# Half of the first projection between the modulation weights, a small row table for seven blocks, and the last two LN1 tiles in the expert stage

## The chip, the cores and the metric

The kernel runs on one core of one Trainium2 chip. The metric is the device time of one execution in microseconds (us); what is compared is the median of several timed runs. A core has five engines that run side by side, each with its own list of instructions: TensorE (PE: matmuls, with PEld for its weight loads), VectorE (DVE), ScalarE (ACT), GpSimd (POOL) and SyncE (SP, which here only issues DMA transfers). They wait for each other by semaphores. Sixteen DMA engines, shared by all queues, move data between device memory and the on-chip memory. TensorE writes its products into eight PSUM banks; the other engines read them from there.

## The reference

One inference step of one encoder layer, in float32, on 512 prompt rows and 32 sample rows of width 1024. Cut to what matters:

```python
sh1, sc1, gt1, sh2, sc2, gt2 = split(silu(c) @ ada_w + ada_b)     # modulation, one row for prompt, one for sample
h = x * (1 + sc1) + sh1
gq, gk, gv, gr, ga, sq, sk, sv = split(h @ w_in)                  # first projection
mix = concat(gated_linear_attention(...), window_attention(...)) @ w_o
x = layer_norm(ALPHA * x + gt1 * mix, ln1_g, ln1_b)
h2 = x * (1 + sc2) + sh2
# experts: best of 4 groups, then the best 2 of its 8 experts, each a gated MLP of width 256
y = sum over the two picked experts of weight * ((silu(h2 @ w_gate[e]) * (h2 @ w_up[e])) @ w_down[e])
x = layer_norm(ALPHA * x + gt2 * y, ln2_g, ln2_b)
```

## The kernel before, in words

**Front.** Weights come in units of 1 MB into a ring of places (list `units`, SP's loop at L469; a unit whose place was used before waits until that use is over, `freed`). The first eight are the modulation weights `ada` of the pairs p = 0, 2, 1, 3 (`LEAD`), two units each; then come the units of the input projection: gq, gk, sq0, sq1, kv, gv0, gv1, gr0, gr1. `ada(p, bank)` (L1035) multiplies silu(c) with one pair's weights: 8 small matmuls for the bias and 64 for the weights, which leave two rows in each of four 32-row strips of a PSUM bank. VectorE copies the four strips into `modst` (`mod_evac`, L1595), four matmuls turn two pairs into columns (L1074), and VectorE makes shift and scale out of them (L1605, L1606): pairs 0 and 2 give the k-blocks 0 to 3 of h's shift and scale, pairs 1 and 3 the blocks 4 to 7.

The projection runs in three products of rounded operands: every float32 matrix is split into a high part and a low remainder, and high x high, high x low and low x high are added (`PARTS`). ScalarE makes the high part of h for each k-block (L791, L792; `hH`), VectorE the low part (L1618; `hL`); for weights it is `high_unit` on ScalarE (L800) and `low_unit` on VectorE (L1625). `proj_t(tb, ...)` (L1083) then computes one block of 128 output columns (16 for block 0, ga) for all 544 rows, in two token halves of 272, over 8 k-blocks and three parts: 48 matmuls. Block 0 is ga, 1 and 2 are gq, 3 and 4 gk. ga is what the gate chain (z, L1115, then VectorE, ScalarE and VectorE again) starts from.

**Middle.** Attention and gated linear attention (GLA) follow, then the output projection (L1358) tile by tile, the first LayerNorm with residual on VectorE (`residual`, `modulated`), the modulated rows h2 (stored to device memory for the gathers), and the router's logits (`route`). In the GLA stage TensorE also does the six further modulation pairs; ScalarE copies their strips with four linked copies each (`evac_mod`, L915 to L920). The turn of a GLA tile (`gla_turn`, L1338) waits for that copy and for the gated product of VectorE (L1800), as both use bank 5.

**Expert stage.** All rows go through the experts in blocks of up to 64 row pairs; 36 blocks (`BLOCKS`) are always run. Which rows a block holds is computed on the chip: VectorE turns the router's picks into ranks and block numbers, two one-hot tables are multiplied on TensorE (rank_hot x block_hot, 40 matmuls, L1439) and give, for each place of each of 52 blocks, the row to gather (`srci`); 40 more (L1447) give the weights, one more (L1497) the order in which the experts' weights are to be loaded (`ordi`). The first seven blocks hold fixed experts (the last seven), each at most one block; only from the eighth on does the order matter. GpSimd gathers each block's rows by an indirect DMA (L703) two blocks ahead; TensorE turns them (L1457), multiplies with gate and up (L1471), turns the hidden rows (L1479) and multiplies with down (L1490); VectorE weights the rows and GpSimd scatters them.

The expert weights (3 x 1 MB each) stream through five places for gate and up and seven for down. SP issues them in the written order `ORDER` (loop at L510), each with its wait: the first two places are the ring's, places 2 to 4 lie in `late_w`, over the memory of the earlier stages, and wait for (pe_y, NT), (h2_ready, NP) and (x_norm, NT): for place 4 that is the last normalised row tile. From expert 5 on a load waits until the place's former user has had its gate and up products (`gate_up_free`); the sixth expert's gate waits for block 0. Seven down matrices have places of their own.

**LN1's g and b.** The rows x, after the first LayerNorm's statistics, are still to be scaled by g and shifted by b for the last residual. For tiles 0 to 2 VectorE does so in its turn; for tile 3 (`x_scale(NP - 1)`, L1887, `x_shift(NP - 1)`, L1993) and the sample tile (L2009, L2010) inside the router's chain. ScalarE then multiplies by ALPHA (`scale_x`). The g and b of the second LayerNorm are broadcast in the expert stage by TensorE from a small tile `crow` (`LN2_AT`, blocks 12, 14, 16, 18) and copied by ScalarE.

The wait list before the first block stands in two engines: TensorE at L1494 and VectorE at L2061:

```python
            pe.wait_ge(tbl_ready, 1)
            pe.wait_ge(wsl_ready, 2)
            pe.wait_ge(tbl_ready, 2)
            pe.matmul(bank[4][0:2, 0:E], ecol[:, 0:1].to_broadcast([E, 2]), neg_jump[0:E, :], start=True, stop=True).then_inc(pe_wtb, 1)
            turn_x(0, 16, None)
```

## Time and profile before

| | us |
|---|---|
| median of 3 timed runs (lowest, highest) | 653.65 (653.55, 653.93) |
| the profiled execution | 651.25 |
| its span, first to last instruction | 649.5 |

| engine | busy us | share of the span |
|---|---|---|
| TensorE matmuls | 562.1 | 87% |
| VectorE | 321.5 | 50% |
| ScalarE | 150.3 | 23% |
| GpSimd | 127.3 | 20% |

The mean granted TensorE clock is 0.936. The core moves 167.42 MB by DMA, 162.63 MB of it read from device memory; of the 16 DMA engines' span the SyncE queue's transfers take 62.2%. The shares are means over stages with different limits: TensorE has the larger part of the chain of waits up to about 480 us, the loads of expert weights have it from there to 598, and VectorE and TensorE share the last 50 us. Busy time of TensorE is modelled at its ends and is no measure of its speed. In the rows below, times are microseconds from the first instruction.

### The profile page before, as it was taken

The page shows a single profiled execution, that of the slowest core. Times are in us where ns is not written, and L with a number is a line of the kernel's source. Part 1 is how long each engine was busy: PE and PEld are TensorE (multiplying, and loading weights), DVE is VectorE, ACT ScalarE, POOL GpSimd, SP SyncE. Part 2 cuts the span into 40 slices and gives each one's busy share as a digit, 9 for nine tenths or more (in the row PEclk, how much of TensorE's full clock was granted, in tenths as well). Part 3 has the DMA queues.
Part 4 walks back from the last instruction along what each step waited for, and adds up shares of the span by engine and source line. Part 5 has one row for each costly group of instructions (what it writes and reads, how often), then busy time and mean ns, then how long its engine had stood idle before and what let it go on. Part 6 is the DMA issues. An engine that isn't in the chain of part 4 may idle for free.

```text
span 649.5 us, 11449 instructions
## 1 busy us (share of the span) xinstructions
PE 562.1 (87%) x4698; PEld 361.0 (56%) x4698; DVE 321.5 (50%) x602; ACT 150.3 (23%) x396; POOL 127.3 (20%) x163
## 2 busy tenths in 40 slices
PE   2769999999999788999953799999999999978790
PEld 1539899967777564455542565555555555534220
DVE  2382437066662671596588534343434443433265
ACT  0542423133546453011120100001111000000131
POOL 6000000010001113000011223333333333322122
PEclk9869999989999997999975699999999999999895
DMA  8993242000301999942199799999999999998253
GB/s 293 374 272 88 86 101 75 2 17 1 130 2 56 387 354 288 356 180 86 36 382 379 294 389 409 410 412 411 411 407 410 408 411 409 412 411 339 83 212 129
DMA packets 68461, 167.42 MB, mean 258 GB/s; under 512 B 21404, under 2 KB 25364, under 8 KB 64308
## 3 DMA queue, kind: packets, MB, share of 16 engines
q1 hardware_dynamic: 58004, 150.81, 62.2%
q0 software_dynamic: 7712, 13.05, 5.7%
q10 hardware_dynamic: 2688, 2.77, 1.2%
q8 instruction: 39, 0.64, 0.4%
q14 instruction: 18, 0.15, 0.1%
HBM read 162.63 MB, written 14.45 MB: 273 GB/s over the span
## 4 chain that ended last, share of the span: by engine, by line
PE 56%; SPq 15%; DVE 11%; DMA 9%; ACT 5%; issue 4%; DVEq 0%; ACTq 0%
SPq L497 13%; PE bank L1471 11%; PE bank L1358 9%; PE bank L1097 9%; PE bank L1490 5%; PE bank L1183 5%; DMA ring<-in_moe_w_up_dram 3%; DMA ring<-in_ada_w_dram 3%; DMA x_tok<-in_x_sample_dram 2%; PE bank L1051 2%; PE bank L1165 2%; PE bank L1457 1%; PE bank L1209 1%; PE bank L1243 1%; DVE x_tok L2107 1%
## 5 line engine op out<-in xcount | busy, mean ns | idle before, releaser
L1471 PE MATMUL bank<-late_w,xT 128*64 128x256 f32 x672 | 80.1, 389 | 4.6 <-DMA late_w<-in_moe_w_up_dram 4.6
L2035 DVE COPY xT<-bank 128x512 f32<-128x512 f32 x38 | 26.3, 691 | 105.5 <-PE bank L1457 105.5
L1471 PEld LDWEIGHTS bank<-late_w,xT 128*64 128x64 f32 x672 | 48.6, 135 | 39.7 <-issue 8.4
L1471 PE MATMUL bank<-ring,xT 128*64 128x256 f32 x480 | 58.5, 395 | 6.5 <-DVE xT L2035 3.3
L703 POOL DMA_INDIRECT xg<-h_scratch,srci x38 | 39.3, 1034 | 113.7 <-PE bank L1457 94.1
L710 POOL DMA_INDIRECT expert_rows<-ye,dsti x36 | 45.4, 1261 | 64.6 <-DVE ye L2059 64.6
L980 ACT ACTIVATE sgl<-bank 128x128 f32<-128x128 f32 x36 | 10.0, 278 | 196.7 <-PE bank L1471 196.7
L1471 PEld LDWEIGHTS bank<-ring,xT 128*64 128x64 f32 x480 | 35.0, 137 | 32.4 <-issue 10.5
L2059 DVE TENSOR_TENSOR ye<-bank,S 128x512 f32<-128x512 f32 x36 | 24.9, 692 | 36.8 <-issue 34.5
L1097 PE MATMUL bank<-h_high,ring_r 128*128 128x272 f32 (+2 forms) x224 | 32.4, 293 | 0.0
L1183 PE MATMUL bank<-ring_r,h_high 128*128 128x512 f32 x112 | 31.3, 421 | 0.0
L1051 PE MATMUL bank<-ring,csT 128*2 128x128 f32 x704 | 28.3, 317 | 3.2 <-DMA ring<-in_ada_w_dram 1.6
L1358 PE MATMUL bank<-ring,areaA 128*128 128x512 f32 x64 | 31.0, 641 | 0.0
L1490 PE MATMUL bank<-late_w,hT 128*64 128x512 f32 x128 | 31.0, 605 | 0.0
L1097 PEld LDWEIGHTS bank<-h_high,ring_r 128*128 128x128 f32 x224 | 29.8, 188 | 1.0 <-issue 0.2
L1358 PE MATMUL bank<-ring,areaB 128*128 128x512 f32 x64 | 28.1, 592 | 0.0
L2051 DVE SCALAR_TENSOR_TENSOR S<-S,wsl 128x512 f32<-128x512 f32 x36 | 27.1, 752 | 1.3
L1051 PEld LDWEIGHTS bank<-ring,csT 128*2 128x2 f32 x704 | 18.9, 95 | 11.6 <-issue 5.1
L1457 PE MATMUL bank<-ident,xg 128*128 128x128 f32 x152 | 25.1, 288 | 0.0
L1183 PEld LDWEIGHTS bank<-ring_r,h_high 128*128 128x128 f32 x112 | 21.1, 197 | 6.0 <-issue 1.6
L1625 DVE TENSOR_TENSOR ring_r<-ring,ring_r 128x2048 fp32r<-128x2048 f32 x6 | 13.6, 2286 | 17.2 <-ACT ring_r L800 17.2
L1457 PEld LDWEIGHTS bank<-ident,xg 128*128 128x128 f32 x152 | 21.5, 208 | 0.5 <-issue 0.4
(381 smaller groups left out, 888.5 us busy)
## 6 DMA issues: line engine op xcount, KB each, us to landing
ring<-in_ada_w_dram SPq DMA_DIRECT2D x22, 1024.0 KB, 10.9
late_w<-in_moe_w_gate_dram SPq DMA_DIRECT2D x18, 1024.0 KB, 19.4
late_w<-in_moe_w_up_dram SPq DMA_DIRECT2D x18, 1024.0 KB, 22.0
ring<-in_moe_w_gate_dram SPq DMA_DIRECT2D x14, 1024.0 KB, 18.4
ring<-in_moe_w_up_dram SPq DMA_DIRECT2D x14, 1024.0 KB, 21.6
late_w<-in_moe_w_down_dram SPq DMA_DIRECT2D x14, 1024.0 KB, 21.7
ring<-in_moe_w_down_dram SPq DMA_DIRECT2D x10, 1024.0 KB, 22.7
ring<-in_w_in_dram SPq DMA_DIRECT2D x7, 1024.0 KB, 5.4
```

Source lines behind the costliest of these rows:

```text
L497: sp.dma_start(dst, expert_src(e, r)).then_inc(w_gu[k] if r < 2 else w_dn[k], 16)
L703: pool.indirect_dma_start(out=xg[:, a, :], out_offset=None, in_=h2_d[:, :], in_offset=bass.IndirectOffsetOnAxis(ap=srci[:, BLOCKS[b][1]:BL ...
L710: pool.indirect_dma_start(out=yb_d[:, :], out_offset=bass.IndirectOffsetOnAxis(ap=dsti[:, BLOCKS[b][1]:BLOCKS[b][1] + 1], axis=0), in_=ye[ ...
L1051: mm = pe.matmul(bank[bk][32 * t:32 * t + 2, 0:P], cs3[:, :, k], w[2 * k // KD][:, k % (KD // 2), t * P:(t + 1) * P], start=False, stop=(k ...
L1097: mm = pe.matmul(bank[bk + tb % 2][0:m, 0:ts.stop - ts.start], w[pw][:, k, cs], hHL[ph][:, k, ts], start=(ph + pw == 0 and k == 0), stop=( ...
L1183: mm = pe.matmul(bank[3 + m % 2][0:r, :], hHL[ph][:, half * KD // 2 + k, tok(j)], w[pw][:, k, :], start=(half == 0 and ph + pw == 0 and k ...
L1358: mm = pe.matmul(bank[1 + 2 * (j % 2) + half][0:r, :], mix, v[:, kk, half * 512:(half + 1) * 512], start=(k == 0), stop=(k == KD - 1))
L1457: mm = pe.transpose(bank[a][:, k * P:(k + 1) * P], xg[:, a, :].rearrange("p (n k) -> p k n", k=4)[:, k, :], ident[:, :])
L1471: mm = pe.matmul(bank[2 + a][f * C:(f + 1) * C, 0:2 * P], x, w[:, kk, f, :, :], start=(kk == 0), stop=(kk == KD - 1))
L1490: mm = pe.matmul(bank[5 + a][c * C:(c + 1) * C, :], hT2[:, a, f * C:(f + 1) * C], w[:, f, c * HALF:(c + 1) * HALF], start=(f == 0), stop=( ...
L2035: dve.tensor_copy(xT[:, a, :, :], bank[a][:, :].rearrange("p (k n) -> p k n", k=4)).then_inc(xe_ev, 1)
L2051: dve.scalar_tensor_tensor(f, gtw[:, 1, :], wsl[:, 1, c:c + 1], f, ALU.mult, ALU.add).then_inc(y_part, 1)
```

## The change

Four edits go together.

1. Front: the unit gq is loaded after the second pair, ahead of the pairs p1 and p3 (places and counts follow). The products of blocks 0, 1, 2 (ga, gq) over k = 0..3 are done between the modulation pairs, in six PSUM banks of their own, and those over k = 4..7 behind them. ScalarE's high part and VectorE's low part of gq move between the two halves of h. The bias matmuls of `ada` fill all 32 rows of a strip, so that one copy of 98 partitions evacuates a pair (on VectorE in the front, on ScalarE in the GLA stage), and a memset of GpSimd falls away.
2. A small table of the seven leading blocks (lead_hot, 7 columns) is made ahead of the full one and gives the rows of the first seven gathers (`srce`). The full table's 40 matmuls stand around the first turn, the weight table and the order behind block 0's gate and up products; VectorE's parts move along.
3. LN1's g and b for the last two tiles are broadcast from `crow` in blocks 20, 22, 24, 26 and applied there by VectorE; ScalarE's multiplication follows in block 27.
4. SP's wait for place 4 is for tile 2's normalised rows and the last variance, and expert 5's gate and up stand ahead of expert 6's down.

```diff
-    for p in LEAD:
+    WIN_UNITS = ["gq", "gk", "sq0", "sq1", "kv", "gv0", "gv1", "gr0", "gr1"]
+    for i, p in enumerate(LEAD):
+        if i == 2:
+            units.append((WIN_UNITS[0], 0))
         units += [("ada", 2 * p), ("ada", 2 * p + 1)]
-    PLACE = [n % NR1 if n < NTURN else TURN[(n - NTURN) % NR1] for n in range(N0 + 1)]
+    PLACE = [0, 1, 2, 4, 3, 0, 1, 2, 4] + [4, 0, 1, 2, 3, 4, 0, 1]
...
+        LEAD_BANK = [(3, 0), (4, 0), (7, 0), (0, P)]
+        T_BANKS = [(1, 5), (2, 6), (3, 4)] + [(1 + tb % 2, 5 + tb % 2) for tb in range(3, 10)]
...
-        ORDER = [(R, 2)] + FIRST + [(e, r) for e in (3, 4) for r in range(3)] + [(R + 1, 2)]
+        ORDER = [(R, 2)] + FIRST + [(e, r) for e in (3, 4) for r in range(3)] + [(5, 0), (5, 1), (R + 1, 2)]
...
-                        sp.wait_ge(*((pe_y, NT), (h2_ready, NP), (x_norm, NT))[p - 2])
+                        sp.wait_ge(*((pe_y, NT), (h2_ready, NP), (x_norm, NP - 1))[p - 2])
+                        if p == 4:
+                            sp.wait_ge(v_ready, NT)
...
-            link(pool.memset(modst[:, 0:4 * P], 0.0))
...
+            pool.dma_start(crow[2 * KD:3 * KD, :], ln1_g[0, :].rearrange("(k p) -> k p", p=P)).then_inc(s_ln2, 16)
+            pool.dma_start(crow[3 * KD:4 * KD, :], ln1_b[0, :].rearrange("(k p) -> k p", p=P)).then_inc(s_ln2, 16)
...
-                    in_offset=bass.IndirectOffsetOnAxis(ap=srci[:, BLOCKS[b][1]:BLOCKS[b][1] + 1], axis=0),
+                    in_offset=bass.IndirectOffsetOnAxis(ap=srce[:, b:b + 1] if b < NS else srci[:, BLOCKS[b][1]:BLOCKS[b][1] + 1], axis=0),
...
-            pool.wait_ge(ov_ready, 1)
-            pairs = pool.value_load(ovi[0:1, 0:1], min_val=0, max_val=NOV // 2)
             for e in range(NB + 2):
                 if e < NB:
+                    if e + 2 == NS:
+                        pool.wait_ge(tbl_ready, 3)
...
-                for t in range(4):
-                    ev = act.activation(modst[32 * t:32 * t + 2, p * P:(p + 1) * P],
-                                        bank[5][32 * t:32 * t + 2, 0:P], ACT.Copy)
-                    ev.then_inc(ada_ev, 1) if t == 3 else link(ev)
+                act.activation(modst[:, p * P:(p + 1) * P], bank[5][0:98, 0:P], ACT.Copy).then_inc(ada_ev, 1)
...
+                if e == LN1_AT[3] + 1:
+                    scale_x(NP - 1)
+                    scale_x(NP)
...
+            ada(LEAD[1], *LEAD_BANK[1])
+            columns(1)
+            pe.wait_ge(s_misc, 16 * 7)
+            for ph, pw in PARTS:
+                part(*LEADING[0], ph, pw, early_k)
+            ada(LEAD[2], *LEAD_BANK[2])
+            pe.wait_ge(iw_h, 1)
+            for block in LEADING[1:]:
+                part(*block, 0, 0, early_k)
+            pe.wait_ge(sc_ready, 1)
+            ada(LEAD[3], *LEAD_BANK[3])
+            pe.wait_ge(iw_l, 1)
+            part(*LEADING[1], 0, 1, early_k)
+            columns(3)
+            part(*LEADING[2], 0, 1, early_k)
+            for block in LEADING[1:]:
+                part(*block, 1, 0, early_k)
+            for ph, pw in PARTS:
+                for block in LEADING:
+                    mm = part(*block, ph, pw, late_k)
+                    if ph == 1:
+                        mm.then_inc(pe_t, 1)
...
             pe.wait_ge(hot_ready, 1)
+            pe.wait_ge(gt2_ev, 2)
             for k in range(2):
+                for j in range(NT):
+                    i = k * NT + j
+                    for half in range(2):
+                        mm = pe.matmul(bank[3][half * C:(half + 1) * C, 0:NS], rank_hot[0:ROWS[j], i, :], lead_hot[0:ROWS[j], i, :],
+                                       start=(i == 0), stop=(i == 2 * NT - 1))
+            mm.then_inc(pe_tbl, 1)
...
-            pe.wait_ge(tbl_ready, 1)
-            pe.wait_ge(wsl_ready, 2)
-            pe.wait_ge(tbl_ready, 2)
+            pe.wait_ge(hot_ready, 2)
+            full_table(0)
             turn_x(0, 16, None)
+            full_table(1).then_inc(pe_tbl, 1)
             for e in range(NB + 1):
                 if e < NB:
                     gate_up(e % 2, gu_slot(e), 32 * (BLOCKS[e][0] // R + 1), e + 1, e - 1 if e >= 2 else None)
+                if e == 1:
+                    pe.wait_ge(wsl_ready, 3)
...
+                if e == 0:
+                    weight_table()
+                    expert_order()
...
+                if e in LN1_AT:
+                    q = LN1_AT.index(e)
+                    if q == 0:
+                        pe.wait_ge(ln2_ev, 4)
+                    else:
+                        pe.wait_ge(x_norm, NP - 1 + q)
+                    for c in range(4):
+                        row = 2 * KD + q % 2 * KD + q // 2 * 4 + c
+                        mm = pe.matmul(bank[7][:, c * P:(c + 1) * P], ident[0:4 * KD, row:row + 1].to_broadcast([4 * KD, P]),
                                        crow[:, :], start=True, stop=True)
                     mm.then_inc(ln2_ready, 1)
...
+            link(dve.scalar_tensor_tensor(pick(4), pick(2), float(C), pick(0), ALU.mult, ALU.add))
+            link(dve.tensor_tensor(lead_hot, tile_over(iof[:, E - NS:E], NS), wide(4, NS), ALU.is_equal))
+            dve.tensor_tensor(lead_hot, lead_hot, token_of[:, :, 0:NS], ALU.mult).then_inc(hot_ready, 1)
...
             link(dve.tensor_tensor(held3, hots, tile_over(code, E), ALU.mult))
+            dve.wait_ge(pe_tbl, 1)
+            link(dve.tensor_scalar(small[:, 0:NS], bank[3][:, 0:NS], 2.0, halfc[:, 0:1], ALU.mult, ALU.add))
+            link(dve.tensor_scalar(small[:, NS:2 * NS], small[:, 0:NS], 2.0 * KSTEP, -2.0 * KSTEP, ALU.is_ge, ALU.mult))
+            dve.tensor_tensor(srce[:, :], small[:, 0:NS], small[:, NS:2 * NS], ALU.add).then_inc(tbl_ready, 1)
...
-            x_shift(NP - 1)
-            dve.wait_ge(pe_tbl, 1)
...
-            x_scale(NP)
-            x_shift(NP)
...
+                if e in LN1_AT:
+                    q = LN1_AT.index(e)
+                    c = slice(q // 2 * 512, q // 2 * 512 + 512)
+                    dve.wait_ge(ln2_ready, 4 + q + 1)
+                    dve.wait_ge(x_norm, NP - 1 + q)
+                    for j in (NP - 1, NP):
+                        x = x_tok[0:ROWS[j], j, c]
+                        op = dve.tensor_tensor(x, x, bank[7][0:ROWS[j], :], (ALU.mult, ALU.add)[q % 2])
+                    op.then_inc(x_norm, 1)
```

## Rows read from the trace of the kernel before

**Rows 1.** Chain of waits, 20 to 63 us: start, length (us), what.
```profile
25.19 10.46 DMA ring<-in_ada_w_dram
...
38.90 0.62 PE bank L1074 x4
...
39.75 0.18 DVE shsc L1606
...
44.15 18.75 PE bank L1097 x137
```

**Rows 2.** Windows: length, busy us by engine, clock, DMA share, GB/s.
```profile
324.00:358.00 34.00, 16.48 (x224) 12.55 (x217) 30.44 (x85) 5.11 (x11) 5.29 (x9) 0.65 1.00 373
358.00:364.00 6.00, 3.83 (x36) 3.08 (x34) 5.29 (x14) 1.06 (x1) 2.58 (x2) 0.50 0.32 99
...
384.00:598.00 214.00, 206.44 (x1478) 112.53 (x1474) 88.42 (x163) 19.29 (x68) 74.27 (x65) 1.00 1.02 408
```

**Rows 3.** Chain of waits, 353 us to the end of the weights.
```profile
353.78 2.91 PE bank L1439 x40
...
365.65 5.17 PE bank L1471 x32
...
576.58 21.69 DMA ring<-in_moe_w_up_dram
```

**Rows 4.** Timeline, 22 to 52 us: start, busy us, engine, line.
```profile
22.87 0.40 PE L1045 MATMUL bank<-adab,ident 24*2 24x128 f32 x8
...
23.20 1.93 PE L1051 MATMUL bank<-ring,csT 128*2 128x128 f32 x64
...
28.49 0.31 ACT L787 ACTIVATE areaC_r<-wga 128x128 fp32r<-128x128 f32 x1 [5.23 <-DMA S<-in_state_gla_dram]
...
34.99 0.72 DVE L1618 TENSOR_TENSOR h_low<-areaA,h_high 128x544 fp32r<-128x544 f32 x1
...
43.70 0.40 ACT L792 ACTIVATE h_high<-areaA,shsc 128x32 fp32r<-128x32 f32 x1
...
46.17 1.84 PE L1097 MATMUL bank<-h_low,areaC_r 128*16 128x272 f32 x8
...
50.78 2.16 PE L1097 MATMUL bank<-h_high,ring_r 128*128 128x272 f32 x16
```

**Rows 5.** Windows of the clock (the third number from the end).
```profile
44.10:47.70 3.60, 3.55 (x16) 2.27 (x17) 3.53 (x8) 3.60 (x2) 0.54 (x1) 0.50 1.06 224
47.70:62.70 15.00, 15.00 (x123) 14.28 (x120) 4.25 (x2) 1.35 (x4) 2.11 (x1) 1.00 0.38 100
353.80:361.00 7.20, 6.71 (x80) 6.05 (x80) 6.45 (x20) 1.06 (x1) 2.33 (x2) 0.50 0.68 270
```

**Rows 6.** Timeline, 245 to 249 us, GLA stage.
```profile
245.97 1.15 ACT L918 ACTIVATE modrt<-bank 2x128 f32<-2x128 f32 x4
...
247.10 0.69 DVE L1800 TENSOR_TENSOR areaC<-areaC 128x512 f32<-128x512 f32 x1
...
247.89 0.63 PE L1338 MATMUL bank<-ident,areaC 128*128 128x128 f32 x4 [2.43 <-ACT modrt L918]
```

**Rows 7.** Timeline, 337 to 363 us, router to first block.
```profile
337.46 2.40 SPq L497 DMA_DIRECT2D late_w<-in_moe_w_down_dram  x1
...
346.91 0.82 DVE L1955 TENSOR_TENSOR skT<-seat,pk 128x640 f32<-128x640 f32 x1
...
357.27 0.21 DVE L1997 TENSOR_TENSOR srci<-ent,modrt 128x52 int32<-128x52 f32 x1
...
358.36 1.11 POOL L703 DMA_INDIRECT xg<-h_scratch,srci  x1 [11.38 <-DVE modrt L2000]
...
361.62 0.37 SPq L497 DMA_DIRECT2D late_w<-in_moe_w_gate_dram  x1
...
362.13 1.13 PE L1457 MATMUL bank<-ident,xg 128*128 128x128 f32 x4
```

**Rows 8.** The gathers' line: issue to landing of all 38.
```profile
DMA to landing us min/median/max: 2.9/6.6/7.9
```

251 lines of the change are left out of this document (131 added, 120 removed).

## The prediction

> **What bounds the kernel now.** I read the chain of waits first, then windows for the share of the DMA engines and for the clock, then the timeline of the two stretches that the diff edits, then the landing times of the gathers. The profiled execution took 651.25 us (span 649.5); the median of the three timed runs is 653.65, 2.4 above it. The sum is made on the profiled execution's times, and the difference it gives is taken off the median. A measurement of this kernel can tell about 0.2% (1.3 us) from no change.
>
> Three stretches matter. In the front, the chain goes through the modulation weights until 35.65, then the scale columns (read at 39.93), then 18.75 us of projection matmuls that end at 62.90 [rows 1]. From 324 us on, expert weights flow; the DMA engines' share is 1.00 until 358, 0.32 from 358 to 364, and 1.02 from 384 to 598 [rows 2]. The chain's last long piece is one up matrix landing at 576.58 + 21.69 = 598.3 [rows 3]. So the expert stage ends when the DMA engines have moved everything: up to 598 only two things shorten the time, an earlier start at 324 (everything ahead of it moved up) and less idle time in the gap of 358 to 364. That the first expert block starts earlier on TensorE is worth nothing by itself.
>
> **The front.** Before, TensorE did the modulation pairs p0, p2, p1, p3 and then the blocks ga, gq0, gq1 of the projection in one piece. After, the weights of gq come ahead of p1 and p3, and the half k = 0..3 of the three blocks is done between the pairs. The work is the same; its place changes. On the old times:
> - p2 ends at 23.20 + 1.93 = 25.13 [rows 4], as before. Its evacuation becomes one instruction for four, some 0.9 us less, but that is hidden: ScalarE waits for the small loads until 28.49 [rows 4] before it makes the first high part, in either kernel. The dropped memset on GpSimd at the very start is hidden by the same wait. Without that cover the two would give some 1.5.
> - ga, k = 0..3: VectorE's low part of k = 3 ends at 34.99 + 0.72 = 35.71 [rows 4]. Of its 24 products TensorE has 20 left at 33.3, when the high parts are there: 4.6 us at the lower clock level of 1.2 GHz (1.84 for 8 [rows 4]), so 37.9; at the upper one, 2.4 GHz, VectorE's 35.71 comes last, so some 36.2. I take 37.4, with the level rising on the way, and the upper level from p1 on: the nearest row, the same products standing as close, has 0.50 of the clock in 44.1 to 47.7 and 1.00 behind it [rows 5].
> - p1 (landed by then), 0.40 + 1.93 = 2.33 [rows 4]: 39.75. High products of gq, k = 0..3: 16 in 2.16 [rows 4]: 41.9. p3, whose weights come one unit (some 2.6 us) later than the 35.65 of before: 2.33: 44.25. Eight more products, half of 2.16: 1.05; then the columns, 0.62 [rows 1]: 45.9, and the scale at 46.25. Before it was 39.93. This is the price of the edit: the second half of h starts 6.3 us later.
> - ScalarE makes its four high parts in (43.70 + 0.40) - 39.93 = 4.2 [rows 1, 4]: 50.45. TensorE meanwhile does the 24 early products that are left, to 49.05, and then waits for about 1 us in pieces. After 50.45 there remain some 69 of the late 72, at 0.13 each: 59.4. That end was 62.90.
>
> Gain 3.5, less 0.1 for the pieces: **3.4**. gk's load now waits for p3 (issued at 44.3, some 5 us to land); ScalarE wants it at 50.5, so that is covered by 1 us; without cover it would cost what it is late. The bounds: if the level stays low over these products and p1, as it did over the small table products of 353.8 to 361 (6.71 us busy in 7.2, at 0.50 all through [rows 5]), p1 ends 2.65 us later, and the gain is 0.75. If no time is lost at the low level, 4.5. I take the row of the same shape.
>
> **One evacuation for four in the GLA stage.** Six times ScalarE saves three copies of 0.29 us. The listing gives TensorE's turn at 247.89 to that line, 2.43 us idle. But ScalarE's four copies end at 245.97 + 1.15 = 247.12, and VectorE's gated product at 247.10 + 0.69 = 247.79, 0.1 ahead of the turn [rows 6]: VectorE came last, and its input does not pass through the copies. Some tenths at the other five: **0.3** (0 to 0.9).
>
> **Expert weights and the small table.** Before, the three loads for slot 4 waited for the last normalised row and went at 361.62 [rows 7]; the eleven ahead had drained at 358. The gap's idle time is 6 x (1 - 0.32) = 4.1 us [rows 2]. After, the wait is for things done by 332, and SyncE issues slot 4 right behind the load of 337.46 + 2.40 [rows 7]. Three pieces of 1.05 MB at 408 GB/s [rows 2] are 7.7, the first gathers that now lie in this stretch 0.6: the queue drains at 366.3. The next loads, (5,0) and (5,1), wait for the end of block 0's gate and up products, so that end decides:
> - rank_hot ends at 346.91 + 0.82 = 347.73 [rows 7]. Three short VectorE operations on 10 to 70 elements, about 0.2 each with the hand-over: 348.5. Forty table products: 2.91 with 52 columns [rows 3]; with 7 columns not more, as a narrower product has the same weight to load: 351.4. VectorE runs its chain up to the held codes in that time (2.5). Three short operations: 352.05, where it was 357.27 + 0.21 = 357.48 [rows 7]. The gather follows 0.88 later as before [rows 7]: 352.95.
> - Its landing is what the trace does not show directly. The first gather of before met idle engines; this one meets the weights. All 38: 2.9 / 6.6 / 7.9 us [rows 8]. The median was in the saturated stretch, so 6.6: 359.55.
> - The full block table's VectorE part, whose end released the products of 353.78 [rows 3], now ends 2.1 later, at 355.8; its first 20 products at 357.3, ahead of the landing. Then four transposes 1.13 [rows 7], 20 products 1.45 (VectorE's copy beside them), 362.05; the 32 gate and up products 5.17 [rows 3]: **367.2**, before 370.82.
> - From an issue to a full queue I take 1.2 us (bounds 0.5 and 2, from what of the gap is left behind the issue at 361.62 [rows 2, 7]): flow again at 368.4. Idle 2.1 where it was 4.1: **2.0** gained. The gather at 7.9 gives 0.7. At 2.9 the products of the full table come last, 2.3 us sooner than above: the gap closes and 4.1 is gained.
>
> The weight table (about 3 us of TensorE) and the order now stand behind block 0, so block 1 is only some 2.3 us earlier. (6,0) and (7,0) wait for blocks 1 and 2; by then five pieces (12.8 us and the gathers) keep the queue busy until 382.4, when what block 2 frees begins to arrive, so this is just covered. If not, it costs up to 1.
>
> How the gather shares with the weights is worth a rule: the Trainium skill, DMA: Bandwidth & Descriptors, section Queues, rings and completion order, says that each engine takes turns between the queues that have work, a packet at a time. By it the gather does not stand behind all of SyncE's queue; the 7.9 us maximum agrees, and the sum stays.
>
> **LN1 of the last two tiles.** It frees some 3.7 us of VectorE behind the table, already in the steps above. In blocks 20 to 26 it adds four times 16 matmul pieces of broadcast (as the four for LN2) and 1.4 us of VectorE, where the engines wait for weights: nothing.
>
> Sum: 3.4 + 0.3 + 2.0 = **5.7 us**; 653.65 - 5.7 = **648.0** (profiled: 645.5).
>
> **The rivals.**
> 1. The clock stays low over the early products until p1: front 0.75, in all 3.1, 650.6. For: 353.8 to 361. Against: 44.1 to 47.7.
> 2. The gap only moves: (7,0) or (5,0) waits as long as slot 4 did. Front and evacuation alone, 3.7: 649.9. For: TensorE's block 2 is only 2.3 earlier. Against: five pieces stand queued.
> 3. The gather lands at once: 2.1 more, 645.9. Against: saturated engines.
> 4. Slower: TensorE stays at the low level (0.50) far into the late products, as its waits for h break up the work. Each microsecond of work that the sum has at the upper level then takes two. The point is 5.7 us of such work; if 8 are done so (p1, p3 and the early products of gq are 8.9), the loss is 8, and the time is 656.0. For: at 44.1 the level was 0.50, behind waits for h [rows 5]. Against: from 33.3 to 49 no wait is foreseen.
> 5. The gather stands behind all queued weights after all: it lands at 366.3, block 0 ends at about 373.5, idle 8.4 for 4.1; 3.7 - 4.3: 654.3, no change. Against: 7.9.
>
> **How the numbers follow.** Forecast 0.51 (its own range 646.3 to 649.7), rival 1 0.14, rival 2 0.15, rival 3 0.09, rival 4 0.07, rival 5 0.04. The range for 8 in 10 leaves out rivals 4 and 5, part of 3 and the slow edge of 1: 645.0 to 651.5. Faster: the first four cases with 0.04 taken off for their tails, 0.85; same: rival 5 and 0.03 of the tails, 0.07; slower: 0.08.
>
> **What would show it.** In the profile after: the scale columns near 46 and the first gate product (z) near 59.4; the granted clock at 1.00 from p1 on; the first gather issued 5.4 us sooner against the start of the expert loads and landing in 6 to 7 us; DMA idle of about 2 us ahead of (5,0), none later. Wrong, if the projection ends later than 62, if the gather lands late, or if a second gap opens ahead of (7,0).

## The result, and the profile after

Three timed executions of the changed kernel took 645.22 us in the median (642.81 to 646.62), of the kernel before 653.65: 8.4 us less, ratio 0.9858, 95% interval 0.981 to 0.9905. The forecast was 648.0, 5.7 less, with 645.0 to 651.5 as its range. In three later comparisons the ratio was 0.9905 (0.9874 to 0.9936), 0.9878 (0.9836 to 0.992) and 0.9907 (0.9873 to 0.9941). Taken together, 25 executions of the changed kernel have a mean of 647.2 and 69 of the kernel before 654.3 (standard errors 0.5 and 0.3). Executions more than 1.5% above the fastest of their kernel in the same comparison are left out of the means unless it is said otherwise: one of the kernel before, three of weights_early, one each of gq_later_timed and gq_later_more, none of the changed kernel. So the change is worth 7.1 us, with 1.1 to either side: the direction was right, and by this mean the size a fifth too small.

The profiled executions show much less: 646.62 after, 651.25 before, 4.6 us. What that is about comes with the first experiments. First the stretches that the prediction named. The chain of waits of the changed kernel, 22 to 58 us (start, length, what), against [rows 1]:

```profile
24.20 1.90 PE bank L1064 x64
...
28.64 0.71 ACT h_high L813
...
31.72 3.85 PE bank L1103 x21
35.58 0.35 PE bank L1058 x8
35.93 1.86 PE bank L1064 x64
37.79 2.21 PE bank L1103 x16
40.00 0.35 PE bank L1058 x8
40.35 1.86 PE bank L1064 x64
42.21 1.20 PE bank L1103 x8
...
48.40 8.81 PE bank L1103 x69
```

The reader sees the new order: early products of ga (L1103 at 31.72), pair p1 (L1064), early high products of gq, p3, and the late products from 48.40, which end at 57.21; z begins at 57.14, before at 62.83. Windows of the front (length, busy time by engine, granted clock, share of the DMA engines, GB/s), first of the kernel before:

```profile
27.00:37.00 10.00, 8.08 (x141) 4.18 (x144) 7.35 (x19) 4.35 (x9) 0.00 (x0) 0.51 1.07 374
...
40.90:47.70 6.80, 4.78 (x19) 2.58 (x20) 6.36 (x13) 6.80 (x9) 0.54 (x1) 0.50 0.98 199
```

Then of the changed kernel:

```profile
30.90:34.30 3.40, 2.80 (x13) 1.66 (x13) 3.30 (x8) 2.57 (x3) 0.00 (x0) 0.52 1.06 390
...
37.00:58.00 21.00, 19.99 (x232) 17.66 (x220) 8.85 (x18) 8.07 (x16) 2.65 (x1) 1.00 0.87 181
...
60.70:64.10 3.40, 3.40 (x20) 3.40 (x20) 3.40 (x2) 0.00 (x0) 0.00 (x0) 0.61 0.42 155
```

The clock was at the lower of its two levels for 3.4 us in the front (before for 10.2 and once more for 6.8), then at the upper one from p1 to the end of the late products; a stretch behind z, 3.4 us long, came in its place. The expert stage, against [rows 2] (windows), and the chain around the first gather, against [rows 7, 8]:

```profile
319.90:362.00 42.10, 22.81 (x284) 16.94 (x278) 32.88 (x98) 4.65 (x10) 8.83 (x12) 0.64 1.00 371
362.00:366.00 4.00, 4.00 (x50) 2.94 (x47) 2.04 (x8) 1.56 (x2) 0.62 (x1) 1.00 0.58 174
366.00:592.10 226.10, 223.21 (x1612) 124.00 (x1610) 98.93 (x183) 22.20 (x74) 76.01 (x68) 1.00 1.02 408
```

```profile
349.23 6.83 DMA xg<-h_scratch,srce
...
356.11 1.13 PE bank L1509 x4
357.24 1.42 PE bank L1486 x20
358.66 5.27 PE bank L1523 x32
```

The gap has shrunk from 4.1 us of idle time to 4 x (1 - 0.58) = 1.7. From the first expert load, issued at 319.85, to the last landing at 592.1 it is 272.3 us, where it was 598.3 - 323.4 = 274.9. The gather was issued 29.4 behind the first expert load instead of 35.0.

### The profile page after: what moved, and what is told of

Its sections match the earlier page's. It is cut to its first block, busy times and chain, and to the rows that moved or that the text cites. A ratio compares the mean times of both kernels' runs of the same rounds, so it can differ in the third digit from the quotient of the medians.

```text
span 644.9 us, 11580 instructions
## 1 busy us (share of the span) xinstructions
PE 568.9 (88%) x4770; PEld 369.4 (57%) x4770; DVE 319.6 (50%) x600; ACT 145.7 (23%) x378; POOL 126.8 (20%) x164
## 3 DMA queue, kind: packets, MB, share of 16 engines
q1 hardware_dynamic: 58004, 150.81, 62.8%
## 4 chain that ended last, share of the span: by engine, by line
PE 63%; SPq 10%; DVE 10%; DMA 8%; ACT 5%; issue 4%; DVEq 0%; ACTq 0%; POOLq 0%
PE bank L1523 14%; PE bank L1396 9%; SPq L505 9%; PE bank L1542 7%; PE bank L1140 6%; PE bank L1221 5%; DMA ring<-in_moe_w_up_dram 3%; PE bank L1103 2%; PE bank L1064 2%; PE bank L1509 2%; PE bank L1203 2%; DMA x_tok<-in_x_sample_dram 2%; DMA ring<-in_ada_w_dram 1%; DMA xg<-h_scratch,srce 1%; PE bank L1247 1%
## 5 line engine op out<-in xcount | busy, mean ns | idle before, releaser
L1523 PEld LDWEIGHTS bank<-ring,xT 128*64 128x64 f32 x480 | 34.3, 138 | 28.8 <-issue 6.5
L714 POOL DMA_INDIRECT xg<-h_scratch,srci x31 | 31.6, 1020 | 82.3 <-PE bank L1509 82.3
L1221 PE MATMUL bank<-ring_r,h_high 128*128 128x512 f32 x112 | 29.8, 405 | 0.0
L1064 PE MATMUL bank<-ring,csT 128*2 128x128 f32 x704 | 25.1, 297 | 3.0 <-DMA ring<-in_ada_w_dram 1.6
L1140 PE MATMUL bank<-h_high,ring_r 128*128 128x272 f32 (+2 forms) x160 | 24.6, 302 | 0.0
L1064 PEld LDWEIGHTS bank<-ring,csT 128*2 128x2 f32 x704 | 18.6, 91 | 7.9 <-issue 4.3
L1140 PEld LDWEIGHTS bank<-h_high,ring_r 128*128 128x128 f32 x160 | 22.2, 193 | 0.9 <-issue 0.2
```

The source lines that it names most:

```text
L714: pool.indirect_dma_start(out=xg[:, a, :], out_offset=None, in_=h2_d[:, :], in_offset=bass.IndirectOffsetOnAxis(ap=srce[:, b:b + 1] if b < ...
L1064: mm = pe.matmul(bank[bk][32 * t:32 * t + 2, at:at + P], cs3[:, :, k], w[2 * k // KD][:, k % (KD // 2), t * P:(t + 1) * P], start=False, s ...
L1140: mm = pe.matmul(bank[bk][0:P, 0:ts.stop - ts.start], w[pw][:, k, cs], hHL[ph][:, k, ts], start=(ph + pw == 0 and k == 0), stop=(ph == 1 a ...
L1221: mm = pe.matmul(bank[3 + m % 2][0:r, :], hHL[ph][:, half * KD // 2 + k, tok(j)], w[pw][:, k, :], start=(half == 0 and ph + pw == 0 and k ...
L1523: mm = pe.matmul(bank[2 + a][f * C:(f + 1) * C, 0:2 * P], x, w[:, kk, f, :, :], start=(kk == 0), stop=(kk == KD - 1))
```

## The experiments

Times of single points in the profiles of all kernels, in us: ScalarE released by the small loads; z; the first expert load; from there to the last landing; from there to the end.

memset_back, gq_later, place4_late, no_small_table and four_copies have one execution each (640.6 to 648.5 us), which is too few to compare times, so only lengths of stretches are read from them.

| kernel | small loads | z | first expert load | to last landing | to end |
|---|---|---|---|---|---|
| before | 28.49 | 62.83 | 323.36 | 274.9 | 51.2 |
| before_again | 28.31 | 61.92 | 322.19 | 274.4 | 51.1 |
| after | 27.03 | 57.14 | 319.85 | 272.3 | 52.8 |
| after_again | 26.93 | 58.40 | 322.71 | 271.9 | 51.3 |
| after_third | 26.90 | 58.35 | 324.70 | 273.1 | 51.4 |
| after_fourth | 26.99 | 58.45 | 319.92 | 271.9 | 52.8 |
| front_only | 26.53 | 57.25 | 317.98 | 274.5 | 51.3 |
| expert_only | 28.35 | 64.05 | 325.74 | 271.9 | 53.0 |
| memset_back | 26.83 | 57.95 | 322.56 | 272.1 | 51.2 |
| gq_later | 28.21 | 58.93 | 317.21 | 272.2 | 49.5 |
| gq_later_timed | 28.09 | 59.23 | 320.81 | 272.1 | 50.8 |
| gq_later_more | 28.04 | 58.97 | 323.32 | 271.8 | 51.3 |
| place4_late | 26.44 | 57.20 | 319.94 | 274.5 | 51.2 |
| no_small_table | 26.47 | 57.23 | 317.43 | 278.3 | 51.0 |
| four_copies | 26.75 | 57.35 | 316.07 | 273.4 | 51.1 |
| weights_early | 26.64 | 57.07 | 317.48 | 271.2 | 51.5 |
| weights_early_more | 26.94 | 57.62 | 320.12 | 272.3 | 51.7 |
| gq_later_weights_early | 28.16 | 58.89 | 322.81 | 271.0 | 51.2 |

**The scatter: both kernels again** (no edit).

before_again: 

> The kernel before once more, for a second profile and for the scatter. Theory (the place of the short stretches at the lower TensorE clock differs from execution to execution, each of 3.4 us that falls on busy matmuls costing 1.7 us): times of 651 to 654, and the stretch behind 135 and the one of 250 to 257 shift, come or go, while the front's (27 to 48) stays at 0.50. Rival (the first profile is the odd one and the timed runs differ from it in something else, a slower transfer for instance): the same low stretches in the same places, and another stage that is 2.4 us longer.

after_again: 

> The changed kernel once more. Theory: the change is worth 5.5 to 7 us (3.5 to 4.5 of the front that reach the expert stage, 2.4 of the gap, and the rest by fewer low-clock stretches), so 646.7 to 648.2 on the scale of a before of 653.65, with single executions 1.7 or 3.4 us to either side by where low stretches fall. Rival 1: the profile's difference of 4.6 us is the true one: 649. Rival 2: the timed difference of 8.4 is: 645.2, and the profile then shows a third gain besides front and gap.

after_third: 

> The changed kernel beside these, for their comparison and to narrow its own interval. Theory (path: 5.3 from the front, 2.6 from the gap): 7 to 8.5 us below the kernel before. Rival (the sum of the forecast): 5 to 6.5 below it.

after_fourth: 

> The changed kernel as the yardstick of this call: 645.5 to 647.5, 7 to 8 us below the kernel before. Rival: 5 to 6.5 below it.

The kernel before took 649.47 to 659.02 us, with mean granted clocks of 0.936 and 0.922 at these two ends; a line through the 66 of its executions whose clock is recorded has 3.1 us for each 10 us more at the lower level. The two profiled ones, 651.25 and 649.47 at 0.936, lie below their kernel's mean (654.3 at 0.929); the four of the changed kernel (646.4 to 650.9) do not (647.2 at 0.940). So the difference of two single profiles, 4.6, is too small for a reason of its own: they are no fair pair. The profile of before_again, windows at its low stretches in the front:

```profile
30.00:36.00 6.00, 4.91 (x88) 2.55 (x92) 5.85 (x14) 2.66 (x6) 0.00 (x0) 0.50 1.07 370
...
40.00:46.80 6.80, 4.62 (x20) 2.48 (x21) 6.21 (x13) 6.80 (x10) 0.39 (x1) 0.52 1.04 207
```

The two low stretches of the front are there again, in nearly the same places, the first some 3 us shorter; the one at 136 of the first profile is not, and another is at 214. In three of the four profiles of the changed kernel the low stretch ahead of p1 is twice as long as in the first, and z comes 1.2 to 1.3 later:

```profile
30.30:37.10 6.80, 5.73 (x30) 3.14 (x30) 6.40 (x11) 3.23 (x5) 0.00 (x0) 0.51 0.97 356
37.20:58.00 20.80, 19.79 (x258) 17.77 (x258) 8.78 (x17) 7.12 (x13) 2.65 (x1) 1.00 0.81 160
61.10:67.90 6.80, 6.80 (x29) 6.03 (x28) 4.18 (x4) 0.00 (x0) 0.00 (x0) 0.52 0.36 131
```

That is after_again. A low stretch behind z takes part of z's gain back. From z to the second group of 64 products on `h_sample` (L1134 before, L1172 after) it is 43.7 us where the clock stays at the upper level (before and before_again among others), 45.2 with a low stretch of 3.4 us behind z (after, after_fourth) and 46.7 to 46.8 with one of 6.8 (after_again, after_third).

It follows: the theory of before_again holds for the places of the short stretches; its times, 651 to 654, do not, as the twelve ran from 649.5 to 658.5. The medians of the changed kernel lay 7.1, 9.2 and 8.1 us below the kernel before in the three later comparisons (646.77, 645.81 and 647.8; the last just above what after_fourth expected), so a difference of 4.6, rival 1 of after_again, is out. The sum of the forecast, the rival of after_third and after_fourth, lies just outside the 6.0 to 8.2 of all executions together; the ratios of the single comparisons (6.1 to 8.0 us, each with 2 to 3 to either side) do not exclude it.

**Each half alone.**

```diff
 front_only (the kernel before with edit 1; the expert stage as before)
-    for p in LEAD:
+    for i, p in enumerate(LEAD):
+        if i == 2:
+            units.append((WIN_UNITS[0], 0))
 expert_only (the changed kernel without edit 1)
-        ORDER = [(R, 2)] + FIRST + [(e, r) for e in (3, 4) for r in range(3)] + [(R + 1, 2)]
+        ORDER = [(R, 2)] + FIRST + [(e, r) for e in (3, 4) for r in range(3)] + [(5, 0), (5, 1), (R + 1, 2)]
```

front_only: 

> Only the front and its one-for-four copy. Theory: the first product of z near 57.2 as in the changed kernel (62.83 before), expert loads some 3.5 to 4.5 us earlier, gap of the DMA engines as before (some 4 us idle): 649 to 650. Rival (the sum of the forecast, 3.4 and 0.3): z at 59.4, and 649.95. Rival 2 (the extra of the timed runs comes from the front): 646 to 648.

expert_only: 

> Only the edits of the expert stage: small table, the load for place 4 earlier, LN1 in the blocks, four copies as before. Theory: front as before (z at 62.8), idle time in the gap 1.7 us for 4.1, so 2.4 gained: 651.2. Rival 1 (forecast's 2.0): 651.65. Rival 2 (the extra of the timed runs comes from here, by LN1 or by what follows the gap): 649 or less.

front_only: mean 649.5 of 12 (standard error 0.6), 4.6 below the 45 executions of the kernel before in the same comparison (654.1), with 1.3 to either side; ratio 0.9943 (0.9916 to 0.997). expert_only: 652.7 (0.65), 1.4 below, with 1.4 to either side; ratio 0.9986 (0.9955 to 1.0018). The changed kernel was 7.0 below in it. z of front_only at 57.25 and the 271.9 us of expert loads in expert_only are as the theories had them. z of expert_only is not: expected at 62.8, it came at 64.05, as the clock of the same old front was low from 29.2 to 50.0 without a break. The gap in expert_only:

```profile
368.00:372.00 4.00, 4.00 (x52) 3.01 (x48) 1.96 (x8) 1.56 (x2) 0.93 (x1) 1.00 0.66 190
```

4 x 0.34 = 1.4 us idle, for 4.1. It follows that the two halves add up (4.6 + 1.4 = 6.0 against 7.0, within their errors). The front's 4.6 lies above the 3.7 forecast for it with its copy, but within its error, and the ratio gives just 3.7; that z came earlier than forecast shows in the profiles, not in this time. The 1.4 of the expert half can be told neither from the 2.0 forecast, nor from the 2.4 of its theory, nor quite from nothing. The rivals that put all of the extra into one half (646 to 648 for the front, 649 or less for the expert stage) are out.

**Why z came earlier than forecast: the small loads.** In the changed kernel ScalarE was released at 27.03, not at 28.49. Two edits could do it.

```diff
 memset_back (in the changed kernel)
+            link(pool.memset(modst[:, 0:4 * P], 0.0))
 gq_later, gq_later_timed, gq_later_more (in the changed kernel)
-        if i == 2:
+        if i == 3:
             units.append((WIN_UNITS[0], 0))
```

memset_back: 

> The changed kernel with GpSimd's first memset put back, so that ScalarE issues its seven small loads some 0.6 us later, as in the kernel before. Theory (the small loads land earlier because the 1 KB packets of gq stand in SyncE's queue beside them instead of the 2 KB packets of a modulation unit): they still land at 26.5 to 27.1, and z begins within 0.3 us of where it does without the memset. Rival (they land earlier because they are issued earlier): ScalarE is released at 28.0 or later and z comes 0.6 to 1.2 later.

gq_later: 

> The changed kernel with gq loaded one unit later, behind the two units of p1, so that the queue of SyncE holds only modulation units and x until 15 us, as in the kernel before. Theory (packets of gq): the small loads land at 28.2 to 28.6 as before, and ScalarE's first high part begins 0.7 to 1.0 later than in the changed kernel. Rival (earlier issue, the memset is still gone): they land near 27.0.

The landing of the last small load, from the issues of 0 to 30 us: before, after, gq_later (q1 is SyncE's queue: packets, MB, share of the 16 engines; the other line has the size and us from issue to landing; the issue itself is at 13.32, 13.33 and 13.17):

```profile
q1 hardware_dynamic: 4185, 9.32, 86.0%
...
S<-in_state_gla_dram ACTq DMA_DIRECT2D x1, 128.0 KB, 15.1
```

```profile
q1 hardware_dynamic: 4637, 9.20, 86.3%
...
S<-in_state_gla_dram ACTq DMA_DIRECT2D x1, 128.0 KB, 13.7
```

```profile
S<-in_state_gla_dram ACTq DMA_DIRECT2D x1, 128.0 KB, 15.0
```

memset_back released ScalarE at 26.83, and z came at 57.95, between the 57.14 and 58.45 of the changed kernel: the rival is out. gq_later released it at 28.21, as before; z came at 58.9. All profiles agree: the eleven with gq ahead of p1 released ScalarE at 26.4 to 27.0, the seven others at 28.0 to 28.5. So what brings the small loads forward is gq's megabyte beside them in SyncE's queue in place of a modulation unit. From 13.3 to 27.0 us that queue moved 2058 packets before, 2501 after and 2093 in gq_later, for 4.30, 4.17 and 4.36 MB; gq_later's own extra packets come later. The Trainium skill, DMA: Bandwidth & Descriptors, section Queues, rings and completion order, has the engines take turns between queues by packets. The trace agrees in direction, by 1.4 us: with smaller packets beside them ScalarE's loads would get a larger share. No run changed the packet size alone, so the mechanism is argued, and the effect of the order is shown. TensorE in gq_later:

```profile
32.61 3.13 PE L1103 MATMUL bank<-h_high,areaC_r 128*16 128x272 f32 x13 [0.60 <-ACT h_high L814]
35.53 1.90 PE L1103 MATMUL bank<-h_low,areaC_r 128*16 128x272 f32 x8
37.37 0.42 PE L1058 MATMUL bank<-adab,ident 24*32 24x128 f32 x8
37.72 1.93 PE L1064 MATMUL bank<-ring,csT 128*2 128x128 f32 x64
39.58 2.28 PE L1103 MATMUL bank<-h_high,ring_r 128*128 128x272 f32 x16
41.79 0.42 PE L1058 MATMUL bank<-adab,ident 24*32 24x128 f32 x8
42.14 1.93 PE L1064 MATMUL bank<-ring,csT 128*2 128x128 f32 x64
```

```profile
27.10:37.30 10.20, 5.89 (x24) 3.15 (x24) 7.82 (x14) 6.26 (x10) 0.00 (x0) 0.51 0.96 336
```

With the small loads at their old time, and the low level all through the early products, these end at 37.4, p1 at 39.6, the high products at 41.8, p3 at 44.1, and z is at 58.9: forecast were 37.4, 39.75, 41.9, 44.25 and 59.4.

gq_later_timed: 

> gq behind p1's units, timed (one look gave 640.6, below all 13 executions of the changed kernel, 642.8 to 649.7, though the small loads land 1.2 us later and z begins at 58.9 instead of 57.1 to 58.4). Theory (place of short low-clock stretches, by execution): over many executions it is the changed kernel plus 0.5 to 1.2 us, 646.5 to 648 on the scale of the changed kernel's 646.6, and its low time is the same within a few us. Rival (the order of the loads removes low-clock stretches for good): 641 to 643, with 5 to 10 us less at the low level on the mean.

gq_later_more: 

> gq behind p1's units once more, beside the changed kernel. Theory (what the small loads gave at z counts to the end): slower than the changed kernel by 0.7 to 1.5 us. Rival (z's microsecond is used up in front of the expert stage, by a wait or by low-clock stretches that both orders have to pay): within 0.7 us of it, or faster, with the expert loads beginning no later.

The ten executions of these two that are counted have a mean of 645.25 (0.6), 2 us below the changed kernel (647.2); ratios to the kernel before 0.9855 (0.9809 to 0.9901) and 0.9844 (0.9812 to 0.9875), granted clock 0.943 for 0.940. Most of the 2 us hangs on the two left out (654.03 and 654.07): all twelve have a mean of 646.7 (1.1), 0.5 below. So "faster" is not shown; nor is there a sign of the 0.5 to 1.5 slower that the theory asked for, which this error does not exclude. z is later in all three profiles (58.9 to 59.2, against 57.1 to 58.5). The rival, that this microsecond is used up before the end, fits them: at the second products on `h_sample` they stand at 104.3 in the mean, the four of the changed kernel at 104.1, as the low stretches behind z were shorter or missing (the stretch from z takes 43.7, 45.3 and 46.8 us in them). Whether that is the order or the scatter, three profiles don't settle (the first expert load goes at 317.2, 320.8 and 323.3 in them). What the small loads gave at z is therefore not shown to count at the end.

**The two edits of the gap, each without the other.**

```diff
 place4_late (in the changed kernel)
                             sp.wait_ge(v_ready, NT)
+                            sp.wait_ge(tbl_ready, 3)
 no_small_table (in the changed kernel)
-            full_table(0)
-            turn_x(0, 16, None)
-            full_table(1).then_inc(pe_tbl, 1)
+            full_table(0)
+            full_table(1).then_inc(pe_tbl, 1)
+            turn_x(0, 16, None)
...
-                    in_offset=bass.IndirectOffsetOnAxis(ap=srce[:, b:b + 1] if b < NS else srci[:, BLOCKS[b][1]:BLOCKS[b][1] + 1], axis=0),
+                    in_offset=bass.IndirectOffsetOnAxis(ap=srci[:, BLOCKS[b][1]:BLOCKS[b][1] + 1], axis=0),
```

no_small_table has neither the small table's products nor VectorE's parts of it.

place4_late: 

> The changed kernel with the three loads for place 4 held back until the full table's rows are there (about 39.6 us behind the first expert load; in the kernel before they went 38.3 behind it), so the small table does its work alone. Theory (the idle gap is the time between the draining of eleven loads and these three): idle time of the DMA engines ahead of them 4 to 6 us, and from the first expert load to the last landing 274.5 to 276, as in the kernel before (274.6) or worse, where the changed kernel has 272.1. Rival (what the gap gave up came from the earlier end of block 0): 272 to 273.

no_small_table: 

> The changed kernel with the early loads for place 4 but without the small table: all gathers take their rows from the full table, whose 40 products stand ahead of the first turn. Theory (the loads behind place 4 wait for block 0's gate and up products, so the early loads alone only move the gap): first gather some 5 to 6 us later than in the changed kernel, block 0 likewise, idle time 6 to 7.5 us, and 276.5 to 278 from the first expert load to the last landing. Rival (the early loads alone close the gap): 272 to 273.

Windows at the gap, place4_late, then no_small_table:

```profile
350.00:355.00 5.00, 1.49 (x20) 1.22 (x20) 3.77 (x14) 0.00 (x0) 1.83 (x2) 0.50 1.02 411
355.00:362.00 7.00, 5.98 (x42) 3.92 (x44) 3.73 (x12) 0.00 (x0) 0.99 (x1) 0.51 0.27 78
```

```profile
355.00:360.00 5.00, 0.65 (x3) 0.65 (x4) 0.00 (x0) 0.00 (x0) 0.01 (x1) 0.50 1.03 409
360.00:369.00 9.00, 8.12 (x63) 5.31 (x61) 4.73 (x16) 1.56 (x2) 1.35 (x2) 0.69 0.18 44
```

With the loads for place 4 held back the idle time is 7 x 0.73 = 5.1 us, and the stream takes 274.5, as before the change: the earlier block 0 alone gives nothing. Without the small table it is 9 x 0.82 = 7.4, and the stream takes 278.3 (0.3 more than the theory's range), 3.7 longer than before the change: expert 5's loads, now next in the queue, were issued 49.8 us behind the first expert load instead of 44.1, behind a block 0 that is later. Both theories hold, both rivals are out, as far as one execution of each can say. Of the 2.4 us neither edit owns a part; each alone is worth nothing or less.

**Four copies or one.**

```diff
 four_copies (in the changed kernel)
-                act.activation(modst[:, p * P:(p + 1) * P], bank[5][0:98, 0:P], ACT.Copy).then_inc(ada_ev, 1)
+                for t in range(4):
+                    ev = act.activation(modst[32 * t:32 * t + 2, p * P:(p + 1) * P],
+                                        bank[5][32 * t:32 * t + 2, 0:P], ACT.Copy)
+                    ev.then_inc(ada_ev, 1) if t == 3 else link(ev)
```

four_copies: 

> The changed kernel with ScalarE's four copies of a modulation pair in the GLA stage instead of one. Theory (TensorE's turns wait for VectorE's gated product, not for these copies): the last turn again has 2.4 us of idle time ahead of it and the distance from the first to the last of these pairs stays as in the changed kernel within 0.2 us. Rival (ScalarE is in the path): up to 0.9 us longer per pair, 1 to 4 us in all.

The timeline at the last turn, of the changed kernel, then of four_copies, against [rows 6]:

```profile
242.43 0.26 ACT L932 ACTIVATE modrt<-bank 98x128 f32<-98x128 f32 x1
...
243.56 0.69 DVE L1867 TENSOR_TENSOR areaC<-areaC 128x512 f32<-128x512 f32 x1
...
244.36 0.63 PE L1376 MATMUL bank<-ident,areaC 128*128 128x128 f32 x4 [2.41 <-issue]
```

```profile
239.96 1.15 ACT L933 ACTIVATE modrt<-bank 2x128 f32<-2x128 f32 x4
...
241.10 0.69 DVE L1870 TENSOR_TENSOR areaC<-areaC 128x512 f32<-128x512 f32 x1
...
241.89 0.63 PE L1379 MATMUL bank<-ident,areaC 128*128 128x128 f32 x4 [2.42 <-ACT modrt L933]
```

The copy is done 1.7 us ahead of the turn where it is one, 0.8 where it is four, and the turn waits 2.41 and 2.42: it starts 0.1 behind VectorE's product in both. The listing names ScalarE in one and nothing in the other, and neither is the cause. One turn earlier the four copies do come last: in four_copies that turn waits 0.30 us for ScalarE, in the kernel before too,

```profile
241.13 0.66 PE L1338 MATMUL bank<-ident,areaC 128*128 128x128 f32 x4 [0.31 <-ACT modrt L918]
```

and in the changed kernel it does not wait. Little of this arrives: from the first of the four turns to the last it is 21.23 us in the changed kernel and 21.15 in four_copies. The term is at most 0.1, and the rival (1 to 4 us) is out.

**What is left of the gap.**

```diff
 weights_early, weights_early_more (in the changed kernel)
-        ORDER = [(R, 2)] + FIRST + [(e, r) for e in (3, 4) for r in range(3)] + [(5, 0), (5, 1), (R + 1, 2)]
+        ORDER = [(R, 2)] + FIRST + [(e, r) for e in (3, 4) for r in range(3)] + [(R + 1, 2), (5, 0), (5, 1)]
...
+                    sp.wait_ge(pe_tbl, 2)
...
             full_table(0)
+            weight_table()
             turn_x(0, 16, None)
...
                 if e == 0:
-                    weight_table()
                     expert_order()
```

gq_later_weights_early has these edits and that of gq_later.

weights_early: 

> The changed kernel with the weight table ahead of the first turn, in the time in which TensorE waits for the first gather, and expert 6's down matrix ahead of expert 5's gate and up again, so that one more load stands in the queue while block 0 runs. Theory (what is left of the gap is the time between the draining of the queue and the end of block 0): idle time ahead of expert 5's loads 0 to 0.5 us instead of 1.7, 270.3 to 271 from the first expert load to the last landing instead of 272.1, and 1 to 1.7 us faster than the changed kernel. Rival (the gap moves to expert 7's loads, which wait for block 2): 272, no faster.

weights_early_more: 

> Weight table ahead of the first turn and expert 6's down matrix ahead of expert 5's loads, timed again (the first look: 271.2 us from the first expert load to the last landing, 272.1 to 273.1 in the changed kernel; a new idle piece of 0.7 us ahead of expert 7's loads). Theory: 0.8 to 1.7 us faster than the changed kernel. Rival (low-clock stretches of the longer tail take it back): within 0.5.

gq_later_weights_early: 

> Both edits together. Theory: weights_early's gain of about 1 less what gq_later costs, 646 to 647. Rival (both are worth something): 643 to 645.

Windows of weights_early:

```profile
363.00:367.00 4.00, 3.30 (x30) 2.61 (x32) 2.35 (x7) 0.82 (x2) 1.00 (x1) 1.00 0.98 342
...
375.00:377.00 2.00, 2.00 (x16) 1.06 (x13) 0.91 (x3) 0.00 (x0) 1.03 (x1) 1.00 0.63 115
```

The gap ahead of expert 5 is all but closed in this execution, and 2 x 0.37 = 0.7 us stand idle around expert 7's loads, issued at 374.87: the rival's wait, at a part of its price. In weights_early_more both pieces show, some 0.7 and 0.9. The stream took 271.2, 272.3 and 271.0 us (expected were 270.3 to 271), 272.3 in the mean of the changed kernel: 0.8 less, where single streams of the changed kernel differ by up to 1.3. Timed, weights_early had 0.9832 (0.9749 to 0.9916) and 0.9837 (0.9799 to 0.9875) of the kernel before, mean 644.2 (1.1, nine executions), against 647.2; the combination 645.9 (1.05), ratio 0.9851 (0.9815 to 0.9888). The 3.0 us between the two means hang on the three executions left out (649.5 to 650.5), as the changed kernel's own, up to 652.3, are all kept: with them the mean is 645.6 (1.1), 1.6 below, with 2.4 to either side. So the stream's 0.8 fits, and that the kernel is faster at all is not shown. The combination adds nothing to it that can be told.

## Why the prediction was right or wrong

**The wrong step is the front's term**, by the end of ga's early products (37.4) and with it z (59.4). It was 3.4 (bounds 0.75 to 4.5). At z it was 5.7 in the profiled execution, past the upper bound, and 4.3 in the mean of four profiles of the changed kernel against two of before (58.1 against 62.4). Over all eleven profiles with gq ahead of p1 and the three with the old front it was 5.3 (57.6 against 62.9), of which 4.5 were left at the second products on `h_sample` (102.6 against 107.1). Timed, front_only gave 4.6 with its copy (1.3 to either side), where 3.7 were forecast. Two things stood wrong in it.

- "that is hidden: ScalarE waits for the small loads until 28.49 ... in either kernel" took the landing of the small loads for a fixed time. It is a result of what shares the DMA engines with them, and the change puts other packets there: 27.03. The step had even looked for a cover and named what it costs without it ("some 1.5"), but asked only whether the cover hides the evacuation and the memset, and not whether the change moves the cover itself. At z it is worth 0.5 to 0.8: gq_later's three profiles have 58.9 to 59.2, the changed kernel's three with the long low stretch 58.4. At the end it is not shown to count.
- The clock: "37.4, with the level rising on the way" for the end of ga's early products. With a low stretch of 3.4 us it was 35.6, and z 57.1; with one twice as long, in after_again, it was 36.7, and z 58.4. When the stretch ends counts, too: in front_only, four_copies and the two weights_early profiles it is as long, but runs from 28.0 to 28.8 until 35.0 to 36.0, and z is at 57.1 to 57.6. The row at 44.1 to 47.7 [rows 5] was the right neighbour, but it is one draw of a stretch whose length and place differ between executions. The upper bound of 4.5 had no room for the two together.

Where neither differs, the working holds: gq_later's TensorE rows follow it within 0.3 us up to p3 and within 0.5 at z, though its level was low until 37.3.

**The copy** (0.3): 0.1 at most. The reading that VectorE comes last at the last turn, against what the listing names, was right. The "some tenths at the other five" had no row shown behind them; the trace has one, the 0.31 at 241.13, and next to nothing of it is left at the last turn.

**The gap** (2.0): 2.4 by the stream (274.7 to 272.3), 1.4 by expert_only's time, with 1.4 to either side. Its steps came as worked out: gather issued 5.6 us sooner against the first expert load (5.4 forecast), landing after 6.83 (6.6), block 0's products at 363.9, which is 44.1 behind the first load (43.8), idle 1.7 (2.1). That (7,0) is just covered held: the share is 1.02 from 366 to the end of the stream. The dependence of the two edits on each other was not in the prediction, which priced them as one; had one been left out, the gain would have been none or a loss.

**LN1**: nothing was forecast, and the stream of expert_only, which holds it, is no longer than the table and the loads explain; no run has it alone, so this is argued.

**The rivals.** Rival 1 (low until p1) was partly there: in three of four profiles the low stretch lasted to the start of p1, and z was still at 58.4, 4.4 sooner: its price, 0.75 left of the front, had p1 itself at the low level, and in none of them p1's 64 products are, but for their first 0.2 us at most. (By the prediction's own rows that price is 0.5 + 2.33 = 2.8 us later, not 2.65; nothing hangs on it.) Rivals 2, 3 and 5 are out by the windows and the landing, rival 4 by a clock of 1.00 from there to the end of the late products in all four profiles.

**The base.** The sum was made on one execution and taken off the median. That execution was 3.1 us below its kernel's mean, and the 1.3 us that the prediction expected to tell from no change is less than one comparison can: the first one's interval reaches 3 us to either side. The 8.4 of that comparison, against 7.1 over all executions, is then in part luck of three draws.

The terms by place (4.3 at z, 2.4 of stream) add up to 6.7, and the timed 7.1 agrees within its error; but the profiled spans differ by only 648.6 - 646.2 = 2.4 us (means of two and four), because the changed kernel's executions lose 3.3 us between z and the first expert load and 0.9 behind the last landing. Of the 3.3, 2.3 are the low stretch right behind z, which all four have and the two of before lack. It is not shown to come from the change: five of the eleven profiles with this front lack it too, and expert_only, whose front is the old one, has it (66.8 to 70.4). From z to the first expert load the eighteen profiles take 258.3 to 266.4 us.

The timed executions of before run at 0.929 and its two profiled ones at 0.936, so they too must hold more low stretches than these two show; no trace of that kernel shows where. From 0.929 to 0.940 is some 15 us less at the low level, which by the line above would be worth 4.7 of the 7.1 us: an estimate, and part of it is the front's own, where the low stretches became shorter. How much of the 7.1 is path and how much is less time at the low level stays open.

## What to carry to other kernels

A wait that serves as a cover is itself a result: before an edit is priced at nothing behind a transfer's landing, look at what the edit puts beside that transfer in the other queues. Two edits of one gap can each be worth nothing and 2.4 us together (one execution of each shows it here), so follow the queue to the next wait before pricing either. And where single executions of one kernel lie 9 us apart, read lengths of stretches from a profile, not differences of its total, and look at what a mean does when the slowest executions are put back.

## What the runs showed of the hardware

- The same transfer, issued at the same time (13.3 us), landed 1.4 us sooner when 1 MB of another queue's traffic beside it came in smaller packets (2501 for 2058 in 13.3 to 27.0 us, for 4.17 and 4.30 MB); that the packets are the reason is argued.
- One program's executions on one core, with the same data and in one comparison, took 649.5 to 659.0 us, with mean granted clocks of 0.936 to 0.922. A short low stretch behind a wait of TensorE came, or failed to come, at the same place from one execution to the next: behind z it lasted 3.4 us in the first profile of the changed kernel, 6.8 in after_again, and in gq_later the clock is 1.00 from 59 to 75. The next 44 us of work took 45.2, 46.7 and 43.7 us in these three.
- The first gather, issued into saturated DMA engines, landed at 356.1, while the weights queued ahead of it kept them busy until 363.4. All 38 gathers of the changed kernel took 5.2 to 8.3 us, of the kernel before 2.9 to 7.9 [rows 8].
